# Gating the expert rows on VectorE, with x1 stored ahead into the odd sums of a mixture-of-experts layer

**Trace summary.** How to read it: one execution, slowest core, us unless ns; L and a number is a source line. 1 busy time by engine, 2 the same in 40 slices (tenths; PEclk the granted TensorE clock), 3 DMA queues, 4 the chain that set the end, 5 groups by cost and what they waited for, 6 DMA issues and landing times.

```text
span 1587.8 us, 24910 instructions
## 1 busy us (share of the span) xinstructions
PE 1470.7 (93%) x5963; PEld 923.0 (58%) x5964; DVE 956.1 (60%) x1897; ACT 594.9 (37%) x887; POOL 424.1 (27%) x496
## 2 busy tenths in 40 slices
PE   5898999999999999899999999999999999999930
PEld 3465444445444444577777777777777777777610
DVE  5364466510243264777787787677667777688739
ACT  5101001021311211555565565455445555566512
POOL 0891000000000000133333333333333334334410
PEclk9898999999999999899999999999999999999965
DMA  8531333310430341789899899889878789899763
GB/s 305 162 91 65 120 120 118 135 40 0 161 124 40 134 184 63 282 289 359 266 340 362 273 371 323 259 279 307 291 238 301 248 307 339 270 360 365 250 204 153
DMA packets 115429, 353.11 MB, mean 222 GB/s; under 512 B 22905, under 2 KB 59706, under 8 KB 90178
## 3 DMA queue, kind: packets, MB, share of 16 engines
q1 hardware_dynamic: 89482, 279.30, 46.0%
q0 software_dynamic: 24192, 68.71, 19.2%
q10 hardware_dynamic: 1720, 4.67, 0.8%
HBM read 310.21 MB, written 61.36 MB: 234 GB/s over the span
## 4 chain that ended last, share of the span: by engine, by line
PE 86%; DVE 6%; DMA 3%; issue 2%; ACT 1%; SPq 1%; ACTq 0%; DVEq 0%; POOLq 0%; POOL 0%
PE ps L1233 18%; PE ps L1005 15%; PE ps L1219 9%; PE ps L1217 9%; PE ps L1218 9%; PE ps L1082 6%; PE ps L1205 5%; PE ps L1161 3%; PE ps L964 2%; PE ps L921 2%; PE ps L1182 1%; PE ps L1224 1%; PE ps L1142 1%; DMA w2t<-in_w 1%; PE ps L1132 1%
## 5 line engine op out<-in xcount | busy, mean ns | idle before, releaser
L1713 DVE TENSOR_TENSOR w_parts<-w_raw,w_parts (+1 forms) x256 | 296.5, 1220 | 47.0 <-ACT w_parts L810 39.0
L1233 PE MATMUL ps<-w2t,hidT 128*128 x664 | 307.9, 607 | 4.7 <-ACT hidT L852 4.7
L1217 PE MATMUL ps<-w_parts,xgh 128*128 (+1 forms) x664 | 294.6, 444 | 5.9 <-DVE xgl L1704 5.9
L810 ACT ACTIVATE w_parts<-w_raw (+1 forms) x256 | 249.7, 1046 | 57.0 <-issue 36.1
L1219 PE MATMUL ps<-w_parts,xgl 128*128 (+1 forms) x664 | 262.2, 395 | 0.0
L1218 PE MATMUL ps<-w_parts,xgh 128*128 (+1 forms) x664 | 259.9, 391 | 0.0
L1005 PE MATMUL ps<-hT,win 128*128 128x512 f32 x576 | 251.4, 593 | 1.5 <-ACT U L699 0.8
L1233 PEld LDWEIGHTS ps<-w2t,hidT 128*128 128x128 f32 x664 | 120.3, 191 | 125.9 <-issue 125.9
L1905 POOL TENSOR_TENSOR pwt<-pwt 128x1 f32<-128x1 f32 x165 | 58.7, 356 | 477.8 <-DVE slot_id L1656 335.3
L1005 PEld LDWEIGHTS ps<-hT,win 128*128 128x128 f32 x576 | 107.9, 190 | 132.2 <-issue 131.0
L1882 POOL DMA_INDIRECT ffn_d<-yo,row_id x83 | 176.1, 2122 | 20.7 <-issue 20.4
(11 more groups left out here) (323 smaller groups left out, 1501.1 us busy)
## 6 DMA issues: line engine op xcount, KB each, us to landing
w_raw<-in_w SPq DMA_DIRECT2D x128, 1024.0 KB, 10.1
w2t<-in_w SPq DMA_DIRECT2D x64, 1024.0 KB, 11.7
wada<-in_w_ada SPq DMA_DIRECT2D x16, 1024.0 KB, 5.4
win<-in_w_in SPq DMA_DIRECT2D x18, 512.0 KB, 6.4
ada<-in_w_ada SPq DMA_DIRECT2D x4, 2048.0 KB, 17.1
ffn_d<-zrow SPq DMA_DIRECT2D x10, 512.0 KB, 5.0
ffn<-ffn_d SPq DMA_DIRECT2D x10, 512.0 KB, 9.1
x_tok<-in_x SPq DMA_DIRECT2D x8, 512.0 KB, 6.5
```

The lines of the kernel that those rows point to most:

```text
L810: a.activation(w_parts[:, bass.ds(high_of(e) + n * (W13 // 4), W13 // 4)], raw[:, bass.ds(low_of(e) - W_LO + n * (W13 // 4), W13 // 4)], A ...
L1217: t.matmul(ps[:, b, :], xgh[b][:, k, :], high[:, :, k, :], start=(k == 0), stop=False)
L1233: mm = t.matmul(ps[:, bank + n, :], hidT[b][:, k, :], w[:, bass.ds(third(e) * FK + k, 1), n * 512:(n + 1) * 512], start=(k == 0), stop=(k ...
L1713: tt(w_parts[:, bass.ds(low, W13 // 4)], raw[:, bass.ds(low - W_LO, W13 // 4)], w_parts[:, bass.ds(high_of(e) + n * (W13 // 4), W13 // 4)] ...
```

**Old kernel.**

| | before |
|---|---|
| time, median of 3 (range) | 1587.91 us (1585.7 to 1588.33) |
| profiled execution: its own time | 1589.55 us |
| profiled execution: span | 1587.8 us |
| busy: TensorE, VectorE, ScalarE, GpSimd | 93%, 60%, 37%, 27% of the span |
| low parts of the weights on VectorE (L1713) | 256 instructions, four per expert, mean 1220 ns |
| copy of the expert rows on ScalarE (L845) | 83 instructions, mean 1010 ns |
| last loads of the even sums (L638) | last issued at 1535.4 us, slowest landing after 18.2 us |

**Reference program.**

```python
x = x + gate1[:, None, :] * y
h2 = modulate(rms_norm(x, g_ffn), shift2, scale2)
ffn = swiglu(h2, ws1, ws3, ws2) + routed_experts(h2, ...)   # swiglu: (silu(h@w1) * (h@w3)) @ w2
x = x + gate2[:, None, :] * ffn
return rms_norm(x, g_final)
```

**Patch.** VectorE instead of ScalarE takes the second product out of PSUM, for the shared expert and for the routed ones, and multiplies it by `gate2` on the way; in an expert block this stands behind the low parts of the next expert's weights. `x1` is stored into `ffn_d[1]` as its starting value, in place of zeros, and `gate2` is loaded into the place of `x1`. The closing stage adds the two sums and normalises, without gates and without `x1`. TensorE has one more wait for `s_ey` behind the loop.

```diff
@@ sync
                 q.dma_start(h2_v[:, i], h2[:, i % 2]).then_inc(s_h2st[i % 2], 16)
+                q.dma_start(ffn_v[1][:, i], x1[:, i]).then_inc(s_xst, 16)
...
-            for i in range(NT + 1):
-                q.dma_start(ffn_d[1][i * P:(i + 1) * P, :], zrow[:]).then_inc(s_zst, 16)
+            for f in ffn_d:
+                q.dma_start(f[SEQ:ROWS, :], zrow[:]).then_inc(s_zst, 16)
+            q.wait_ge(s_xst, 16 * NT)
+            q.wait_ge(s_ssr, NT)
+            q.dma_start(gate2[:], modrow(5)).then_inc(s_bc, 16)
@@ scalar, pair(j)
                     new_expert(act, i + 1, weights_high)
-                    if isinstance(i, int) and i == 1:
-                        continue
-                    reached(act, s_e2, i - 1)
-                    reached(act, s_sc[b], 16 * stored)
-                    rows_out(b)
@@ tensor, behind the loop
             pe.wait_ge(s_ehe, last)
+            pe.wait_ge(s_ey, (n_less_2 // 2) * 2 + 1)
             product2(e, 1)
@@ vector
+            def shared_rows(t):
+                dve.wait_ge(s_m2, t + 1)
...
+                tt(shy[t % 2][:].rearrange("c (n f) -> c n f", n=2), ps[:, 4 + 2 * (t % 2):6 + 2 * (t % 2), :],
+                   gate2[:].rearrange("c (n f) -> c n f", n=2), ALU.mult).then_inc(s_sy, 1)
...
             weights_low(0)
+            shared_rows(NT - 1)
             turned_low(0, 0)
...
+            def rows_out(b, bank=6):
+                tt(yo[b][:].rearrange("c (n f) -> c n f", n=2), ps[:, bank:bank + 2, :],
+                   gate2[:].rearrange("c (n f) -> c n f", n=2), ALU.mult).then_inc(s_ey, 1)
...
                     onehot(i + 3, 1 - b)
                     new_expert(dve, i + 1, weights_low)
+                    if not (isinstance(i, int) and i == 1):
+                        reached(dve, s_e2, i - 1)
+                        reached(dve, s_sc[b], 16 * stored)
+                        rows_out(b)
@@ vector, closing stage
-            for i in range(NT):
-                f = ffn1[:, i]
-                dve.wait_ge(s_x[i], 48)
-                step(tt(f, f, gate2[:], ALU.mult))
-                step.run(tt(x1[:, i], x1[:, i], f, ALU.add))
-            step.settle()
...
                     dve.wait_ge(s_even[min(i, 2 + i // 4)], 32)
-                    step(tt(f, f, gate2[:], ALU.mult))
-                    tt(x1[:, i], x1[:, i], f, ALU.add).then_inc(s_x2, 1)
+                    dve.wait_ge(s_x[i], 48)
+                    tt(f, f, ffn1[:, i], ALU.add).then_inc(s_x2, 1)
```

More of the change, by code:

```diff
@@ L196, in layer_kernel @@
         res = at("res", RW + 32 * KIB, [P, NT, D])
-        gate2 = at("gate2", RX + 16 * KIB, [P, D])
+        gate2 = at("gate2", RH, [P, D])
         gfin = at("gfin", RX + 10 * KIB, [P, D])
@@ L371, in layer_kernel @@
         s_zst = sem("spare_rows_stored")
+        s_xst = sem("x1_stored")
         s_zr = sem("zero_rows")
@@ L406, in layer_kernel @@
         s_even = s_ada0
-        s_fbc = sem("final_rows_loaded")
         s_x2 = sem("x2_ready")
@@ L544, in _ @@
                 q.dma_start(h2_v[:, i], h2[:, i % 2]).then_inc(s_h2st[i % 2], 16)
+                q.dma_start(ffn_v[1][:, i], x1[:, i]).then_inc(s_xst, 16)
             q.wait_ge(s_zr, 1)
-            q.dma_start(ffn_d[0][SEQ:ROWS, :], zrow[:]).then_inc(s_zst, 16)
-            for i in range(NT + 1):
-                q.dma_start(ffn_d[1][i * P:(i + 1) * P, :], zrow[:]).then_inc(s_zst, 16)
+            for f in ffn_d:
[3 more added lines that the diff above has]
+            q.dma_start(gate2[:], modrow(5)).then_inc(s_bc, 16)
             q.wait_ge(s_op, NT)
@@ L594, in _ @@
             q.wait_ge(s_syst[1], 16 * 4)
-            q.dma_start(gfin[:], bcast(g_final, P)).then_inc(s_fbc, 16)
-            q.dma_start(gate2[:], modrow(5)).then_inc(s_fbc, 16)
+            q.dma_start(gfin[:], bcast(g_final, P)).then_inc(s_bc, 16)
             def blocks_up_to(e):
@@ L812, in weights_high, with store_shared @@
                      .then_inc(s_whi, 1)
+            def store_shared(t):
+                act.wait_ge(s_sy, t + 1)
+                act.dma_start(ffn_v[0][:, t], shy[t % 2][:]).then_inc(s_syst[t % 2], 16)
             for i in range(NT + 1):
@@ L822, in _ @@
                     a.activation(sil[i % 2][:], ps[:, i % 2, 0:FE], ACT.Silu).then_inc(s_sl, 1)
[L823 to L831, removed]
+                if i >= 2:
+                    store_shared(i - 2)
+            store_shared(NT - 1)
             n_blocks = act.value_load(nblk[0:1, 0:1], min_val=NE, max_val=MAX_BLOCKS)
-            n_less_2 = act.value_load(nblk[0:1, 1:2], min_val=NE - 2, max_val=MAX_BLOCKS - 2)
             def turned_high(i, b):
@@ L842, in turned_high @@
                                  ps[:, 4 + kq, :].rearrange("p (k c) -> p k c", k=4), ACT.Copy).then_inc(s_xgA, 1)
-            def rows_out(b, bank=6):
-                a.activation(yo[b][:].rearrange("c (n f) -> c n f", n=2), ps[:, bank:bank + 2, :], ACT.Copy)\
-                 .then_inc(s_ey, 1)
             def silu(b):
@@ L858, in pair @@
             def pair(j):
-                for i, b, stored in ((2 * j + 1, 1, j - 1), (2 * j + 2, 0, j)):
+                for i, b in ((2 * j + 1, 1), (2 * j + 2, 0)):
                     if not (isinstance(i, int) and i == 1):
@@ L882, in _ @@
             hidden_turned(0)
[L883 to L888, removed]
             a.activation(rs[:, 0, 0:1], eps[:], ACT.Sqrt).then_inc(s_rms, 1)
@@ L894, in _ @@
                     act.wait_ge(s_ssf, i)
-                a.activation(shy[0][:], x1[:, i], ACT.Square, accum_out=ss[:, 4, i:i + 1]).then_inc(s_ssf, 1)
+                a.activation(shy[0][:], ffn[:, i], ACT.Square, accum_out=ss[:, 4, i:i + 1]).then_inc(s_ssf, 1)
                 act.wait_ge(s_ssf, i + 1)
@@ L1270, in _ @@
             last = (n_blocks // 2) * 2
+            n_less_2 = pe.value_load(nblk[0:1, 1:2], min_val=NE - 2, max_val=MAX_BLOCKS - 2)
             e, e_last = expert(last - 1), expert(last)
@@ L1676, in second_slots @@
                 slots(1, 1)
+            def shared_rows(t):
+                dve.wait_ge(s_m2, t + 1)
+                if t == 0:
+                    dve.wait_ge(s_bc, 80)
+                if t >= 2:
+                    dve.wait_ge(s_syst[t % 2], 16 * (t // 2))
+                tt(shy[t % 2][:].rearrange("c (n f) -> c n f", n=2), ps[:, 4 + 2 * (t % 2):6 + 2 * (t % 2), :],
+                   gate2[:].rearrange("c (n f) -> c n f", n=2), ALU.mult).then_inc(s_sy, 1)
             portions = {0: [r_groups], 1: [r_group_choice, r_top], 2: [r_select, r_selected],
@@ L1693, in _ @@
                     tt(hid[b][:], sil[b][:], ps[:, b, FE:2 * FE], ALU.mult).then_inc(s_hd, 1)
+                if i >= 2:
+                    shared_rows(i - 2)
                 for portion in portions.get(i, []):
@@ L1753, in _ @@
             pick_rows(last - 1, 1)
+            dve.wait_ge(s_e2, last)
+            rows_out(1)
             dve.wait_ge(s_sc[0], 16 * (n_blocks // 2))
             pick_rows(last, 0)
-            dve.wait_ge(s_fbc, 32)
-            for i in range(NT):
-                f = ffn1[:, i]
-                dve.wait_ge(s_x[i], 48)
-                step(tt(f, f, gate2[:], ALU.mult))
-                step.run(tt(x1[:, i], x1[:, i], f, ALU.add))
-            step.settle()
+            dve.wait_ge(s_e2, last + 1)
+            rows_out(0, bank=4)
+            dve.wait_ge(s_bc, 96)
             for i in range(NT + 1):
@@ L1772, in _ @@
                     step(v.reciprocal(rs[:, 4, one(i - 1)], rs[:, 4, one(i - 1)]))
-                    v.scalar_tensor_tensor(res[:, i - 1], x1[:, i - 1], rs[:, 4, one(i - 1)], gfin[:],
+                    v.scalar_tensor_tensor(res[:, i - 1], ffn[:, i - 1], rs[:, 4, one(i - 1)], gfin[:],
                                            ALU.mult, ALU.mult).then_inc(s_res, 1)
@@ L1886, in _ @@
             gp.wait_ge(s_h2st[1], 16 * 4)
-            gp.wait_ge(s_zst, 16 * (NT + 2))
+            gp.wait_ge(s_zst, 16 * 2)
+            gp.wait_ge(s_xst, 16 * NT)
             gp.wait_ge(s_tab, 1)
```

**Outcome.** The edit cost 3.8% of the run time.

The changed kernel took 1647.61 us (median of 4 runs, 1645.95 to 1650.04), the kernel before 1586.81 us beside it. The ratio is 1.0384, 95% interval 1.0365 to 1.0404: slower by 3.8%.

The account below looks back on a forecast made before the run. TensorE sets the expert stage's pace with VectorE nearly as full; the copy makes VectorE's round the longer one. 1588 + 65 - 12 + 3 - 17 = 1627 us, 1600 to 1647 in 8 of 10 cases.

Parts of the forecast that it names:

- The main cause: Expert stage: gated copy behind the low parts makes VectorE's round about 11.35 us against TensorE's 10.34; second product waits, single buffer.
- +65 us for the blocks that bring an expert: Expert stage: VectorE's longer round costs about 1.05 us in each of some 62 blocks bringing an expert, +65 us.
- -12 us for late weight loads: Expert stage: slower pace gives late weight loads more time; most of the 14.58 us wait for w2t may go, -12 us.
- +3 us for routing and the first expert: Before the expert stage: eight gated shared rows on VectorE delay routing and the first expert, +3 us.
- -17 us at the end: Closing stage: last even rows land near 1553.6, four tiles and last store follow; end near 1570 instead of 1588, -17 us.
- The rival forecast: Expert stage: VectorE's 0.6 us gaps take up the copy, TensorE never waits, only the end changes; 1574 us; chance of faster 0.08.

**Why the direction was right and the size too small.**

The change was forecast to be slower by 39 us, at 1627 us with a range up to 1647 us. It took 1647.61 us, 3.8% more than the kernel before and just above that range.

**The main cause, right.** The forecast said that the gated copy ends VectorE's round (the time from one block's hidden product to the next), behind the low parts of the weights, and that the second product must wait for it, since there is one product buffer. In the changed kernel the copy ended 56 of TensorE's waits, 60.1 us in all, and TensorE took over VectorE's round of 11.3 us (mean of the 62 rounds with low parts 11.5) in place of its own 10.34. With the copy moved in front of the low parts the kernel took 1571.7 us; with it back on ScalarE (gate of the routed rows left out) 1568.2 us. So place, not work, decides: against the copy on ScalarE, the expert stage (first to last hidden product) takes 76.2 us more with the copy behind the low parts and 2.5 us more with it in front. The place acts in two ways, which moving the copy changes together: in front of the low parts it frees the buffer early, and it also covers a pause of VectorE of some 0.6 us. The Trainium skill, "Perfetto Trace Analysis", section "Optimization Strategy", reads the same gap repeating on the engine that should be saturated as a possible sign of too little SBUF or PSUM for the next tile; the trace agrees in that these 56 waits are for one product buffer; a second buffer was not tried.

**How the loss splits.** With the copy on ScalarE, a multiplication of the same size in the place behind the low parts, for which nobody waits, cost 27.7 us in the expert stage: that is the long round alone (11.08 us in one block), and it shows as a wait of the first product for the low parts of the gathered rows. The copy itself in that place cost 76.2 us. The other 48.5 us come when TensorE also has to wait for its end. Of them 12.7 us lie in the 62 rounds with low parts and 35.8 us in the 20 without. With the idle multiplication these 20 shrank to a mean of 8.89 us (10.13 with the copy on ScalarE alone), so that they made up part of the delay; in the changed kernel, where TensorE itself had been held back, they took 10.67 us. What a late copy costs on a round that is not longer stays open.

**+65 us for the blocks that bring an expert: right.** The forecast was 1.05 us for each of some 62 such blocks. The 62 rounds with low parts took 62.9 us more, some 67 us if the 4 us that the kernel before lost in one of them to a late weight load are set apart (next point): 1.08 us each.

**-12 us for late weight loads: one of two steps that failed.** The forecast that "most of the 14.58 us wait for w2t may go" took a link of the chain of waits for idle time of TensorE. In the kernel before, TensorE was busy for all of the 14.6 us under that link:

```profile
1480.60:1495.20 14.60, 14.60 (x70) 10.91 (x70) 10.04 (x18) 5.62 (x9) 4.88 (x5) 1.00 1.01 332
```

The stretch's busy time of TensorE is the second number. The only round there that was long took 14.47 us, some 4 us over the usual 10.4, with one wait of TensorE of 3.2 us behind the link. So 4 us could be won, not 12.

**Left out, the other step that failed: the rounds without a new expert.** The forecast counted a loss only in the blocks that bring an expert, and put the others at nothing without a reason. The 20 of them took 10.4 us more (mean 10.16 to 10.67 us). VectorE has no low parts there, but at their start the second product still waits for the late copy of the round before.

**+3 us for routing and the first expert: wrong, but small.** The first hidden product started 0.8 us earlier. **-17 us at the end: right in size**, 16.1 us measured, though not by the path forecast: VectorE did not wait for the last even rows with four tiles left, but worked through all eight tiles at 2.53 us each from the landing of the first even rows. Together 67 - 4 + 10.4 - 0.8 - 16.1 = 56.5 us, the 56.4 us between the two spans; the forecast terms sum to 39. Of the 17.4 us between, 10.4 are the rounds left out and 8 the weight loads; the smaller misses nearly cancel.

**The rival forecast.** That the pauses of 0.6 us between VectorE's instructions take up the copy, at 1574 us, was given as the strongest way to the other side. It did not happen with the copy behind the low parts (the pause stayed, 0.76 us in one block), but it is close to what the copy in front of them did: there the pause vanished, the round was 10.42 us and the kernel took 1571.7 us.

**What to carry to other kernels.**

Before moving an operation to an engine that is off the critical path, lay out that engine's whole round beside the limiting engine's, and ask who waits for the operation's end: an evacuation of a single PSUM buffer belongs ahead of work that has slack, here the next weights, not behind it. Work put in front of a pause that the sequencer needs for register loads may cost almost nothing: here 2.5 us in the whole stage. Behind the low parts the same copy made VectorE's round longer by about its full length (11.3 us against 10.1). And a long link in the chain of waits is not idle time: read the busy time of the limiting engine in that stretch before counting on it.

**What the runs showed of the hardware.**

- VectorE's sequencer loads registers while earlier instructions still run. With 1.28 us of comparison queued ahead of them, the loads of two expert numbers and the branch left 0.60 to 0.76 us idle in front of the low parts, in one block each of three kernels; with some 2.4 us queued (comparison and copy, in either order) they left none. With the two loads moved ahead, right behind the low parts of the gathered rows, that pause closed, and one opened behind those rows in 50 blocks, 38.0 us in all. The Trainium skill, "Perfetto Trace Analysis", section "DVE / Act Engine Instruction", says that the sequencer is ready for the next instruction once it has pushed one into the wait queue; the trace agrees, with the pause that closes.
- Waits on TensorE can cost twice. Behind waits of 0.81 and 1.36 us in the changed kernel the second product took 3.70 us; behind one of 1.71 us, in the kernel with the two loads moved ahead, it took 5.39 us at a mean granted clock of 0.69, that is partly at 1.2 GHz and not 2.4, and the next one took 3.68 us again. The length of the wait alone does not decide it: in that kernel ten waits of 1.67 to 2.38 us were followed by 5.39 us and others, of up to 2.21 us, by 3.7 us at 1.00; in the changed kernel waits of 1.74 and 1.87 us were followed by 5.39 us and one of 1.79 us by 3.69 us.
